# First query/key projection of a four-layer kernel: 512 moving columns, halves added by VectorE

## The edit

qk0's tiles become wide tiles, in the banks 0 and 1 for even chunks and 2 and 3 for odd ones. ScalarE copies the second half of each bank, and VectorE adds the first half to it (`add_halves`) before the scores may use the chunk. VectorE does this behind the softmax normalisation and the output normalisation of its step, between the two halves of the weight split. Scores of even pairs move from the banks 4 and 5 to 2 and 3, which they share with the odd chunks, and those of odd pairs to 4 and 5, with the waits that this needs. The output projection fills its banks in the order 0, 1, 2, 3.

```diff
-QK_BANKS = (0, 1)
-SC_BANKS = ((4, 5), (2, 3))
+SC_BANKS = ((2, 3), (4, 5))
 SC_LAST = PAIRS - 2
-WO_BANKS = {"wo0": (0, 2, 1, 3), "wo1": (0, 1, 2, 3), "wo3": (0, 1, 2, 3)}
+WO_BANKS = {"wo0": (0, 1, 2, 3), "wo1": (0, 1, 2, 3), "wo3": (0, 1, 2, 3)}
...
-            return SC_BANKS[j % 2 if a == 0 and j < SC_LAST else 0]
+            return SC_BANKS[j % 2 if a == 0 and j < SC_LAST else 1]
...
-                if name == "qk0":
-                    b = bank(QK_BANKS[i % 2])
-                    if i % 2:
-                        ins = nc.scalar.copy(qkT[:, at:at + 2, :].rearrange("p f t -> p (f t)"), b)
-                    else:
-                        for f in range(2):
-                            ins = nc.scalar.activation(qkT[:, at + f, :], b[:, f * S:(f + 1) * S],
-                                                       ACT.Copy, scale=scale * 2.0 ** (at + f + 1))
-                    ins.then_inc(copied, 1)
+                b0 = 2 * (i % 2)
+                if name == "qk0" and i % 2 == 0:
+                    for f in range(2):
+                        ins = nc.scalar.activation(qkT[:, at + f, :], bank(b0 + f)[:, S:2 * S],
+                                                   ACT.Copy, scale=distance_scale(at + f))
+                    ins.then_inc(qk_half, 1)
                     return
-                b0 = 2 * (i % 2)
-                if name == "qk3":
+                if name != "qk1":
                     nc.scalar.activation(qkT[:, at:at + 2, :], ps[:, b0:b0 + 2, S:2 * S], ACT.Copy,
                                          scale=scale).then_inc(qk_half, 1)
...
-                ve.wait_ge(qk_half, 8 * (a - 1) + i + 1)
+                ve.wait_ge(qk_half, 8 * a + i + 1)
                 at, b0 = qk_tile(qk, i), 2 * (i % 2)
+                if a == 0 and i % 2 == 0:
+                    for f in range(2):
+                        ins = nc.vector.scalar_tensor_tensor(
+                            out=qkT[:, at + f, :], in0=bank(b0 + f)[:, 0:S],
+                            scalar=distance_scale(at + f), in1=qkT[:, at + f, :], op0=ALU.mult,
+                            op1=ALU.add)
+                    ins.then_inc(copied, 1)
+                    return
...
-                    if a and s < 16:
-                        if s > 1:
-                            half_split(START[qk] + s // 2 - 1 + RING, 0)
-                        add_halves(a, s // 2)
-                        if s > 1:
-                            half_split(START[qk] + s // 2 - 1 + RING, 1)
-                    elif 3 <= s < STEPS - 1:
-                        split(START[qk] + s // 2 - 1 + RING)
+                    chunk = START[qk] + s // 2 - 1 + RING
+                    if 1 < s < 16:
+                        half_split(chunk, 0)
+                    elif 16 < s < STEPS - 1:
+                        split(chunk)
                     if a == 0 and 0 <= j < PAIRS:
                         normalise(2 * j)
                         normalise(2 * j + 1)
                     if a == 0 and 0 <= j - 1 < PAIRS:
                         norm_o(j - 1)
+                    if s < 16:
+                        add_halves(a, s // 2)
+                    if 1 < s < 16:
+                        half_split(chunk, 1)
...
-                    if a or j > SC_LAST:
+                    if a or j >= SC_LAST:
...
-                    if s == 2 and a:
+                    if s == 2:
                         pe.wait_ge(v_ok, 4 * a + 2)
...
                         if s % 2 == 0 and i >= 2:
                             pe.wait_ge(copied, COPY_BASE[qk] + i - 1)
-                        if s == 0:
-                            f_both(QK_BANKS[0], START[qk], x,
-                                   lambda k: pe.wait_ge(xn_lo, 4 * a + k // 2 + 1))
-                        elif s > 1:
-                            f_tile(QK_BANKS[i % 2], START[qk] + i, s % 2, x, between)
+                        if a == 0 and s % 4 == 2 and i >= 3:
+                            pe.wait_ge(max_ok, 2 * (i - 3) + 2)
+                        if a == 0 and s == 0:
+                            wide_both((0, 1), START[qk], x, lambda k: pe.wait_ge(xn_lo, k // 2 + 1))
+                        elif a or s > 1:
+                            wide_tile(2 * (i % 2) + s % 2, START[qk] + i, s % 2, x, between)
...
                             pe.wait_ge(copied, COPY_BASE[qk] + 7)
-                            if a == 0:
-                                pe.wait_ge(max_ok, 2 * SC_LAST)
```

More of the change, by code:

```diff
@@ L438, in near_prob, with distance_scale @@
             return prob[:, j % 4, :].rearrange("p (n k) -> p n k", k=NEAR)[:, t, :]
+        def distance_scale(j):
+            return -0.125 * 2.0 ** (j + 1)
         def score_banks(a, j):
-            return SC_BANKS[j % 2 if a == 0 and j < SC_LAST else 0]
+            return SC_BANKS[j % 2 if a == 0 and j < SC_LAST else 1]
         def pair_out(s):
```

## The program it belongs to

```python
def diff_attention(h, w_qkv, w_o, ...):
    qkv = h @ w_qkv                      # 256 x 1024 times 1024 x 3072
    q, k, v = jnp.split(qkv, 3, axis=-1) # 8 heads, each with two maps of 64
    ...
    def block(args):
        dist = jnp.abs(qpos[:, None] - kpos[None, :]).astype(jnp.float32)
        bias = -slopes[:, None, None] * dist
        s = jnp.einsum('mbhqd,mbhkd->mbhqk', qblk, k) * scale + bias
        a = jax.nn.softmax(s, axis=-1)
        a = a[0] - lam * a[1]
        return jnp.einsum('bhqk,bhkd->bhqd', a, v)
    ...
    o = rmsnorm(o, subln, eps=SUBLN_EPS) * (1.0 - lam_init)
    return o.reshape(B, S, D_MODEL) @ w_o
```

## Where the time went without the edit

| | before |
|---|---|
| time, median of 3 runs | 1211.22 us (1210.52 to 1211.37) |
| profiled execution: its time / its span | 1210.85 us / 1208.8 us |
| TensorE (PE) busy | 1201.3 us, 99% of the span |
| VectorE (DVE) busy | 936.5 us, 77% |
| ScalarE (ACT) busy | 694.0 us, 57% |
| chain that ended last, TensorE's share | 97% |
| between 41.00 and 51.00 us: PE / DVE / ACT busy | 10.00 / 7.83 / 6.40 us |
| between 81.00 and 91.00 us: PE / DVE / ACT busy | 10.00 / 8.27 / 7.81 us |
| granted clock of TensorE in these stretches | 1.00 |

### One profiled run, no edit

One profiled execution on the slowest core, in us unless ns is written; L12 is line 12 of the kernel. 1 busy time (PEld: TensorE's weight loads), 2 busy tenths in 40 slices (PEclk: granted clock), 3 DMA queues, 4 the chain that ended last, 5 costly groups with the idle time before them and its releaser, 6 DMA issues.

```text
span 1208.8 us, 20474 instructions
## 1 busy us (share of the span) xinstructions
PE 1201.3 (99%) x7704; PEld 1076.5 (89%) x7704; DVE 936.5 (77%) x1385; ACT 694.0 (57%) x1022; POOL 70.6 (6%) x92
## 2 busy tenths in 40 slices
PE   9999999999999999999999999999999999999998
PEld 7999888888988998888899998888888889888886
DVE  7887887765787769777568988999757776899943
ACT  7576655544557656555437356666445766666542
POOL 0010000041000000000000100000300200000000
PEclk9999999999999999999999999999999999999999
DMA  9634687655456477765664657765564644777551
GB/s 311 204 121 125 184 242 202 210 187 196 157 193 202 149 192 194 200 180 178 200 200 155 234 141 227 202 194 186 192 200 148 228 139 128 205 207 202 182 197 45
DMA packets 277875, 224.73 MB, mean 186 GB/s; under 512 B 8384, under 2 KB 264656, under 8 KB 277552
## 3 DMA queue, kind: packets, MB, share of 16 engines
q1 hardware_dynamic: 275200, 214.44, 58.4%
q0 software_dynamic: 2032, 8.80, 2.1%
q10 hardware_dynamic: 576, 0.57, 0.1%
HBM read 221.66 MB, written 1.06 MB: 184 GB/s over the span
## 4 chain that ended last, share of the span: by engine, by line
PE 97%; DVE 1%; ACT 1%; issue 1%; DMA 0%; ACTq 0%; POOLq 0%; POOL 0%; DVEq 0%
PE ps L2072 37%; PE ps L2078 19%; PE ps L1949 6%; PE ps L1950 6%; PE ps L1951 6%; PE ps L2045 5%; PE ps L2050 2%; PE ps L2200 2%; PE ps L2202 2%; PE ps L2201 2%; PE ps L2286 2%; PE ps L2288 2%; PE ps L2287 2%; PE ps L2325 1%; PE ps L2342 1%; PE ps L2358 1%
## 5 line engine op out<-in xcount | busy, mean ns | idle before, releaser
L1136 DVE TENSOR_TENSOR wlo<-raw,whi 128x2048 fp32r<-128x2048 f32 x186 | 421.6, 2269 | 102.3 <-ACT whi L684 102.1
L684 ACT CAST whi<-raw 128x2048 fp32r<-128x2048 f32 (+1 forms) x203 | 382.1, 1883 | 135.2 <-PE ps L1951 50.0
L2072 PE MATMUL ps<-x,whi 128*128 128x512 f32 x1408 | 337.2, 391 | 0.0
L2072 PEld LDWEIGHTS ps<-x,whi 128*128 128x128 f32 x1408 | 258.0, 188 | 49.2
L1949 PE MATMUL ps<-x,whi 128*128 128x256 f32 x672 | 193.9, 289 | 0.2 <-DVE wlo L1136 0.2
L1951 PE MATMUL ps<-x,wlo 128*128 128x256 f32 x672 | 190.0, 283 | 0.0
L1950 PE MATMUL ps<-x,whi 128*128 128x256 f32 x672 | 190.0, 283 | 0.0
L2078 PEld LDWEIGHTS ps<-x,wlo 128*128 128x128 f32 x1408 | 180.8, 191 | 7.4
L2078 PE MATMUL ps<-x,wlo 128*128 128x256 f32 x1408 | 183.2, 283 | 0.0
L1949 PEld LDWEIGHTS ps<-x,whi 128*128 128x128 f32 x672 | 128.6, 191 | 1.7 <-issue 1.0
L1950 PEld LDWEIGHTS ps<-x,whi 128*128 128x128 f32 x672 | 128.7, 192 | 0.2
(11 more groups left out here) (225 smaller groups left out, 1442.9 us busy)
## 6 DMA issues: line engine op xcount, KB each, us to landing
raw<-in_ffn_w_in SPq DMA_DIRECT2D x88, 512.0 KB, 5.0
raw<-in_ffn_w_gate SPq DMA_DIRECT2D x44, 512.0 KB, 4.0
raw<-in_ffn_w_up SPq DMA_DIRECT2D x44, 512.0 KB, 5.3
raw<-in_ffn_w_out SPq DMA_DIRECT2D x38, 512.0 KB, 4.1
raw<-in_ffn_w_down SPq DMA_DIRECT2D x32, 512.0 KB, 4.2
raw<-in_na_w_qkv SPq DMA_DIRECT2D x24, 512.0 KB, 4.6
raw<-in_od_w_in SPq DMA_DIRECT2D x24, 512.0 KB, 4.7
raw<-in_da_w_qkv SPq DMA_DIRECT2D x22, 512.0 KB, 5.9
```

Source lines behind the costliest of these rows:

```text
L684: nc.scalar.copy(whi[:, c % RING, 0:n], raw[:, c % RING, 0:n]).then_inc(w_hi, 1)
L1136: nc.vector.tensor_tensor(wlo[:, c % RING, 0:n], raw[:, c % RING, 0:n], whi[:, c % RING, 0:n].bitcast(F32), ALU.subtract).then_inc(w_lo, 1)
L2072: return mm(bank(banks[f]), hi[:, k, cols[f]], x[:, k, :, :].rearrange("p a t -> p (a t)"), start=first, stop=end, skip_group_check=opened ...
```

## Measured

Run time stayed within half a per cent, up by 0.24%.

| | before | after |
|---|---|---|
| time, median of 14 runs each | 1210.78 us (1210.40 to 1211.44) | 1213.78 us (1213.40 to 1214.19) |
| profiled execution: span | 1208.8 us | 1212.3 us |
| TensorE (PE) busy | 1201.3 us | 1200.6 us |
| VectorE (DVE) busy | 936.5 us, 77% | 941.8 us, 78% |
| VectorE busy between 51 and 91 us | 31.59 of 40 us | 33.37 of 40 us |

The kernel became slower: the ratio to the kernel before is 1.0024, 95% interval 1.0017 to 1.0031, or 3.0 us. TensorE is busy for 0.7 us less and the span is 3.5 us longer. The last line of the table says where: the stretch from the first matmul of the projection to that of the next stage is 3.2 us longer. The other 0.3 us lie elsewhere: the projection began 0.44 us later, and what follows the stretch took 1089.06 us against 1089.20.

What follows compares the result with a forecast made beforehand. TensorE was taken to set the time, with 97% of the chain of waits. Gaps of 3.3 us against 1.3 us saved made it 2.0 us longer, 1213.0 us, range 1210.4 to 1215.4.

Steps and rivals of the forecast that it cites:

- the wide tiles save little: First query/key projection on TensorE: same streamed columns, so about 0.08 us saved per tile, 1.3 us over 16.
- TensorE would wait 0.6 us for the values in bank 2: Odd chunk writes bank 2 while VectorE takes the values until about 35.7; TensorE arrives at 35.1, gap 0.6 us.
- the scores would wait 0.7, 0.7 and 1.3 us for the add: Add behind output normalisation ends near 58.0, TensorE arrives near 57.3: gap 0.7 us, twice; near 1.3 before pair 6.
- the sum, 3.3 us of waits against 1.3 us saved: TensorE's gaps at the values and scores, 3.3 us, against the wide tiles' saving, 1.3 us: 2.0 us longer.
- the strongest way to slower: VectorE falls behind between double scores, delaying normalisation: gaps of 1.3 us at each scores, 1215 us; slower overall given 0.38.
- VectorE has idle time enough for the adds: VectorE's added halves, near 0.69 us per chunk and more for even chunks, fit into its idle time.

## Review

### Why the prediction was right in its mechanism and short by one kind of wait

The prediction was 1213.0 us, no change beyond 0.2%, on the slow side. Measured were 1213.78 us against 1210.78, slower by 0.24% (0.17 to 0.31): inside the range, but beyond the 0.2% that was called likeliest. The forecast was a rise of 2.0 us, and 3.0 were measured; that the time came closer than the rise is luck, since the forecast started from 1211.22 us for the kernel before and the runs beside the change gave 1210.78.

The main cause of the measured outcome: VectorE's new add, which the scores now need, stood in its queue behind the normalisation of the attention output, which waited for GpSimd (0.2 us) and then took 0.5 us itself. TensorE stood still before the scores three times, 0.57, 0.62 and 1.26 us, 2.45 of the 4.15 us of gaps in all. With the four odd chunks' adds put ahead of that normalisation, and nothing else changed, two of these gaps closed, the third shrank to 0.47 us, and the kernel took 1212.04 us, 1.7 us less. The Trainium skill's page "DVE: scalar operands, raw-bit mode, write accounting and state across instructions", section "5. Flops that outlive an instruction", says that VectorE's queue is one in-order queue. The trace agrees: the add's input was complete at 57.32 us, and it started at 58.52, right behind the normalisation.

Point by point:

- That the wide tiles save little, 1.3 us over 16 tiles, since they stream the same columns, held, with a little less in the end. A tile took 2.79 us after and 2.88 before, 1.4 us over 16; once every wait was taken away the stretch from the projection's first matmul to the next stage was 1.05 us shorter than before. Where the rest went isn't shown. The Trainium skill's page "TensorE: Matmul & The Clock Gate", section "Back-to-back issue gap", gives 262 cycles for 256 columns and 518 for 512 as the gap of an isolated matmul; as an estimate from that page a tile would save 8 x (3 x 262 - 262 - 518) = 48 cycles, 0.02 us at 2.4 GHz. The trace, at a granted clock of 1.00, the level of 2.4 GHz, shows 0.09 us, and it decides.
- That TensorE would wait 0.6 us for the values in bank 2 held: 0.73 us. With the values in other banks the wait was 0.06 us and the kernel took 1213.33 us, 0.45 us less, which alone is close to what the runs can tell; the stretch was 0.68 us shorter.
- That the scores would wait 0.7, 0.7 and 1.3 us for the add held: 0.57, 0.62 and 1.26.
- The step that failed is the sum, 3.3 us of waits against 1.3 us saved ("Together 3.3 against 1.3"): it put VectorE in TensorE's way in three places, at the values, at two double scores and at the scores of pair 6, and there were four. Its terms came to 3.18 us; another 0.97 us were two waits of the product with the values for the probabilities. In the steps of the even chunks the add and half of the weight split came ahead of the penalty and maximum of an odd pair, and ScalarE's exponentials, its copy of the transposed probabilities and the product followed late in turn (at one of the two, ScalarE waited 1.42 us for the maximum). The prediction had VectorE falling behind only as the strongest way to slower, by a late normalisation and a time of 1215 us. With the split done whole ahead of the normalisation both waits were gone, and the kernel took 1212.14 us, 1.6 us less.
- That VectorE has idle time enough for the adds held, though its share of 51 to 91 us rose from 79% (31.59 of 40 us) to 83% (33.37): with the adds in place, the two reorderings and the other banks together gave 1209.56 us, 1.5 us less than before, and a stage in which TensorE waits for nobody while VectorE is busy for 88% of the same 40 us.

### What to carry to other kernels

When a step moves to an engine that has idle time, what counts is where in that engine's queue it lands: ask for each consumer when its input is ready, what stands ahead of it in the queue, and whether that waits for a third engine. Then follow the instructions behind the insertion as well, down to the engine that sets the time; the waits that were missed here belonged to work that the change hadn't touched. Here fewer and wider matmuls over the same columns saved 0.09 us a tile, 1.4 us over 16 tiles, so three waits of half a microsecond are enough to lose it.

### What the runs showed that was not expected

- By the medians the three single edits gave 1.7, 1.6 and 0.45 us, 3.8 in sum, and all three together 4.2. Read from the stretch they gave 2.01, 1.46 and 0.68 us, 4.15 in sum, and together 4.25. So the difference in the medians doesn't show that the edits help each other. One gap shows it in part: before the scores of pair 6 the split alone took 0.17 us from 1.26 and the add alone left 0.47, but all three left 0.05 (89.95 - 89.69 - 0.21).
- Between profiles the first matmul of this projection came anywhere from 29.19 to 30.89 us, mostly without an edit to what precedes it. What follows the stretch took 1088.97 to 1089.20 us in all seven profiles. Differences under a microsecond are better read from a stretch of one trace (93.31, 91.30, 89.06 us) than from two spans.
